# Picks turned among the sums computed ahead, the gate build on VectorE alone, squares added on VectorE in two norms, and a last expert group over four banks

## What was changed

It makes six edits. (1) In the output projection VectorE adds the squares of seven channel pairs into one, so that the sum over channels takes 4 chunks of TensorE and not 16. (2) The last three halves of the `w_ada` product and one turned row move from the projection to behind the sum of squares, and the query projection opens by quarters of its channels. (3) The second and third tile of picks are turned before the last 32 and the last 8 of the matmuls computed ahead. (4) VectorE builds all eight one-hot tiles of a group, GpSimd none, and its loop over the groups is written out. (5) The last expert group runs its first four channel blocks over four banks: six of eight expert blocks each before the last weights are there, then the other two; later blocks rotate over four banks too. (6) In the final norm VectorE adds half of the squares, ScalarE multiplies by the norm weight, and VectorE then multiplies four channel blocks at once by the root.

```diff
@@ scalar, output projection and second norm @@
-                if j % 2 and j < KC // 2 - 1:
+                if j in (1, 3):
                     ada_out(ADA_BEFORE + ADA_MIXER + j // 2, j // 2 % 2)
             root(vb[:, 0, 0:T], D, stat_ready, 2)
+            ada_out(ADA_TILES - 2, 0)
             for c in range(4):
                 normed_hi(c, 4, m_a2, mods[:, 3 * KC + 4 * c:3 * KC + 4 * c + 4, :])
+            last_mods(ADA_LAST - 2)
             ada_out(ADA_TILES - 1, 1)
@@ sync @@
+                if j < KC // 2 - 1:
+                    load_last(j)
+            load_opening(Q_WQ, 0, w_q_d)
+            load_opening(Q_WQ, 1, w_q_d)
+            load_last(2 * ADA_LAST - 1)
@@ tensor, output projection and second norm @@
-                if j:
-                    square_sum(j - 1, j == 1, False)
-                ada_quad(ada_last, ADA_BEFORE + ADA_MIXER + j // 2, j // 2 % 2, j % 2)
-                if j % 2 == 0 and j:
+                if j < 5:
+                    last_half(j)
+                if j in (2, 4):
                     turn_row(ADA_BEFORE + ADA_MIXER + j // 2 - 1, (j // 2 - 1) % 2)
-            square_sum(KC // 2 - 1, False, True).then_inc(stat_ready, 1)
-            pe.wait_ge(h_half, 3)
+            pe.wait_ge(sq_added, KC // 2 - 1)
+            for k in range(2):
+                pe.matmul(vb[:, 0, 0:T], ones, hF[:, k, :], start=(k == 0), stop=False)
+            pe.wait_ge(sq_ready, KC // 2 + 1)
+            for k in range(KC - 2, KC):
+                last = pe.matmul(vb[:, 0, 0:T], ones, hF[:, k, :], start=False, stop=(k == KC - 1))
+            last.then_inc(stat_ready, 1)
+            for h in range(5, 2 * ADA_LAST):
+                last_half(h)
+            turn_row(ADA_TILES - 2, 0)
...
-            open_quad(pe, Q_WQ, 0, 2 * (CT + 12 + KC // 2))
+            for quarter in range(2):
+                pe.wait_ge(h_half, 4 + quarter)
+                for s in range(4):
+                    open_quarter(pe, Q_WQ, s, quarter, 2 * (CT + 12 + KC // 2))
@@ tensor, picks @@
-            for c in range(AHEAD_TOPK // 2 * KC, AHEAD_TOPK * KC):
+            for c in range(AHEAD_TOPK // 2 * KC, (AHEAD_TOPK - 2) * KC):
                 ahead(c)
             turn_picks(1)
+            for c in range((AHEAD_TOPK - 2) * KC, AHEAD_TOPK * KC - KC // 2):
+                ahead(c)
             turn_picks(2)
+            for c in range(AHEAD_TOPK * KC - KC // 2, AHEAD_TOPK * KC):
+                ahead(c)
@@ vector, gate build @@
-            with dve.Fori(0, G_GROUPS // 2) as i:
-                for b in range(2):
-                    g = 2 * i + b
-                    dve.wait_ge(g_ready, g + 1)
-                    for t in range(8 - ON_POOL):
-                        dve.tensor_scalar(one1[b][:, t, :], iota, i1T[:, bass.ds(8 * g + t, 1)],
-                                          gT[:, bass.ds(8 * g + t, 1)], ALU.is_equal, ALU.mult)
...
+            for g in range(G_GROUPS):
+                b = g % 2
+                dve.wait_ge(g_ready, g + 1)
+                for t in range(8):
+                    c = 8 * g + t
+                    dve.tensor_scalar(one1[b][:, t, :], iota, i1T[:, c:c + 1], gT[:, c:c + 1], ALU.is_equal, ALU.mult)
@@ gpsimd, gate build @@
-            for g in range(G_GROUPS):
-                pool.wait_ge(g_ready, g + 1)
-                for t in range(8 - ON_POOL, 8):
-                    c = 8 * g + t
-                    last = pool.tensor_scalar(one1[g % 2][:, t, :], iota, i1T[:, c:c + 1], gT[:, c:c + 1],
-                                              ALU.is_equal, ALU.mult)
-                last.then_inc(one_pool_ready, 1)
-                if g % 4 == 1 and g > 4:
-                    keep_block(g // 4 - 1)
-            keep_block(TBLKS - 1)
+            for blk in range(TBLKS):
+                keep_block(blk)
@@ vector, output projection @@
                     residual(j, b, 4 * (Q_OUT + j) + 8)
+                    dve.wait_ge(sq_ready, j + 1)
+                    dve.wait_ge(sq_added, j - 1)
+                    dve.tensor_tensor(hF[:, 0:2, :], hF[:, 0:2, :], hF[:, bass.ds(2 * j - 2, 2), :], ALU.add) \
+                        .then_inc(sq_added, 1)
@@ tensor, last expert group and final norm @@
+            q = Q_PEER + NK - 12
+            pe.wait_ge(w_ready, PP * NG - 1)
+            for c in range(4):
+                pe.wait_ge(vb_free, KC * (NG - 1) + min(c, 1) + 1)
+                pe.wait_ge(lo_ready, 4 * q + c + 5)
+                v_blocks(q, c, 1, c, 0, GI - 2)
             pe.wait_ge(w_ready, PP * NG)
-            for c in range(KC):
-                v_unit(Q_PEER + NK - 12 + c // 4, NG - 1, c, 1)
-
-            for k in range(KC):
+            for c in range(4):
+                v_blocks(q, c, 1, c, GI - 2, GI).then_inc(unit_used, 1)
+            for c in range(4, KC):
+                pe.wait_ge(vb_free, KC * (NG - 1) + c - 1)
+                pe.wait_ge(lo_ready, 4 * (q + c // 4) + c % 4 + 5)
+                v_blocks(q + c // 4, c, 1, c % 4, 0, GI).then_inc(unit_used, 1)
+
+            for k in range(2):
+                pe.wait_ge(sq_added, KC // 2 + k)
+                pe.matmul(zb[:, 0, 0:T], ones, sq[:, 4 * k, :], start=(k == 0), stop=False)
+            for k in range(8, KC):
                 if k % 4 == 0:
                     pe.wait_ge(sq_ready, KC // 2 + 2 + k // 4)
-                last = pe.matmul(zb[:, 0, 0:T], ones, sq[:, k, :], start=(k == 0), stop=(k == KC - 1))
+                last = pe.matmul(zb[:, 0, 0:T], ones, sq[:, k, :], start=False, stop=(k == KC - 1))
@@ vector and scalar, final norm @@
+                if c in (9, 13):
+                    k = c - 9
+                    dve.wait_ge(sq_ready, KC // 2 + 2 + k // 4)
+                    mark(dve.tensor_tensor(sq[:, k:k + 2, :], sq[:, k:k + 2, :], sq[:, k + 2:k + 4, :], ALU.add))
+                    settle()
+                    dve.tensor_tensor(sq[:, k, :], sq[:, k, :], sq[:, k + 1, :], ALU.add).then_inc(sq_added, 1)
...
-            for k in range(KC):
-                last = dve.scalar_tensor_tensor(fin[:, k, :], x2[:, k, :], vecs[:, V_GF + k:V_GF + k + 1], rs[:, :],
-                                                ALU.mult, ALU.mult)
+            for k in range(4):
+                dve.wait_ge(fin_scaled, k + 1)
+                rows = fin[:, 4 * k:4 * k + 4, :]
+                dve.tensor_tensor(rows, rows, over(rs[:, :], 4), ALU.mult).then_inc(y_ready, 1)
...
+                for c in range(4 * k, 4 * k + 4):
+                    last = act.activation(fin[:, c, :], x2[:, c, :], ACT.Copy, scale=vecs[:, V_GF + c:V_GF + c + 1])
+                last.then_inc(fin_scaled, 1)
```

More of the change, by code:

```diff
@@ L119, in batches_at @@
     return [i for i in range(NGT // 8) if chunk_unit(32 * i + 31) + delay == n]
-ON_POOL = 2
 ZB = TS + DS
@@ L389, in layer_kernel @@
         one_ready = sem("one_ready")
-        one_pool_ready = sem("one_pool_ready")
         g_ready = sem("g_ready")
@@ L419, in layer_kernel @@
         x2_ready = sem("x2_ready")
+        fin_scaled = sem("fin_scaled")
+        sq_added = sem("sq_added")
         y_ready = sem("y_ready")
@@ L485, in open_unit, with open_quarter @@
             last.then_inc(unit_used, 1)
+        def open_quarter(pe, q0, s, quarter, tile):
+            if quarter == 0:
+                pe.wait_ge(z_free, tile + s + 1)
+                pe.wait_ge(lo_ready, 4 * q0 + s + 5)
+            for j in range(4 * quarter, 4 * quarter + 4):
+                w_h, w_l = hi[s][:, j * P:(j + 1) * P], lo[s][:, j * P:(j + 1) * P]
+                pe.matmul(zb[:, s, 0:T], w_h, act_hi[:, j, :], start=(j == 0), stop=False)
+                pe.matmul(zb[:, s, 0:T], w_h, act_lo[:, j, :], start=False, stop=False)
+                last = pe.matmul(zb[:, s, 0:T], w_l, act_hi[:, j, :], start=False, stop=False)
+            if quarter:
+                last.then_inc(unit_used, 1)
         def open_quad(pe, q0, half, tile):
@@ L535, in load_proj @@
             def load_proj(q0, count, w_d):
-                load_opening(q0, 0, w_d)
-                load_opening(q0, 1, w_d)
                 with sp.Fori(2, count) as j:
@@ L564, in _, with load_last @@
             load_ada_beside(ADA_BEFORE, ADA_MIXER, Q_OUT)
+            def load_last(h):
+                n = ADA_BEFORE + ADA_MIXER + h // 2
+                for k in range(4 * (h % 2), 4 * (h % 2) + 4):
+                    if h >= 2:
+                        sp.wait_ge(ada_used, 8 * n - 8 + k + 1)
+                    sp.dma_start(ada_last[k][:, :], w_ada_d[n, k]).then_inc(tile_here[k], 16)
             for j in range(KC // 2):
@@ L960, in _ @@
             for j in range(KC // 2):
-                if j > 1 and j % 2:
+                if j in (3, 5):
                     last_mods(j // 2 - 1)
@@ L1035, in _ @@
             gate_exp(1)
-            for i in range(AHEAD_TOPK // 2 + 1, AHEAD_TOPK):
+            for i in range(AHEAD_TOPK // 2 + 1, AHEAD_TOPK - 2):
                 ahead_out(i)
@@ L1039, in _ @@
             gate_exp(2)
```

(64 more changed lines are left out.)

## What the kernel has to compute

```python
def _peer(h, wq, keys, u_tab, v_tab):          # cut: one block of tokens
    q = (tb @ wq).reshape(TOK_BLOCK, PEER_HEADS, 2, PEER_DK)
    s = jnp.einsum('thpd,hpkd->thpk', q, keys).astype(jnp.float32)
    sv, si = lax.top_k(s, PEER_TOPK)
    cand = (sv[:, :, 0, :, None] + sv[:, :, 1, None, :])
    fv, fi = lax.top_k(cand, PEER_TOPK)
    i1 = jnp.take_along_axis(si[:, :, 0], fi // PEER_TOPK, axis=-1)
    i2 = jnp.take_along_axis(si[:, :, 1], fi % PEER_TOPK, axis=-1)
    eid = (i1 * PEER_NKEYS + i2)
    g = jax.nn.softmax(fv, axis=-1)
    hid = jax.nn.gelu(jnp.einsum('td,ted->te', tb, u_tab[eid]), approximate=False)
    return jnp.einsum('te,ted->td', g * hid, v_tab[eid])

def _finish(x, mods, ...):
    mix = jnp.concatenate([conv_y, a], axis=-1) @ w_out
    x = x + (1.0 + mods[2]) * mix
    h = _rmsnorm(x, norm2_g) * (1.0 + mods[4]) + mods[3]
    return x + (1.0 + mods[5]) * _peer(h, peer_wq, peer_keys, peer_u, peer_v)
# y = _rmsnorm(x, final_g)
```

## Where the time went without the edit

| what | us |
|---|---|
| median of 3 runs | 2378.07 (2377.19 to 2378.66) |
| profiled execution, its own time | 2380.66 |
| its span in the trace | 2378.8 |
| TensorE busy in the span | 2246.9 (94%) |
| stretch 882 to 968: TensorE, VectorE, ScalarE, GpSimd busy | 78.13, 80.83, 55.68, 72.63 of 86.00 |
| stretch 655 to 675: TensorE busy | 5.55 of 20.00, granted clock 0.67 |
| stretch 2297 to 2356: TensorE busy | 46.41 of 59.00, granted clock 0.94 |
| stretch 2356 to 2379: TensorE busy | 6.93 of 23.00 |
| final multiply of VectorE, 16 instructions | 6.95 |

### One profiled run, no edit

The page is one execution under the profiler, slowest core; times in us unless marked ns, Lnnn a source line. Parts: engine busy times, 40 slices in busy tenths (PEclk is TensorE's granted clock), DMA queues, the critical chain, the costliest instruction groups (busy, mean ns, idle before and its releaser), DMA issues.

```text
span 2378.8 us, 38341 instructions
## 1 busy us (share of the span) xinstructions
PE 2246.9 (94%) x14756; PEld 1951.2 (82%) x14756; DVE 1645.4 (69%) x2954; ACT 925.0 (39%) x1035; POOL 369.8 (16%) x316
## 2 busy tenths in 40 slices
PE   7899999879979989899999999999999999999986
PEld 2498888458969988789998888888888888889985
DVE  1269787344357779677887787777877777766775
ACT  1333323433343217544444344343443443444432
POOL 1053000300000008400111212122112222110000
PEclk9999999879989999999999999999999999999998
DMA  9978767958634453677878898898988989877652
GB/s 380 375 271 284 265 252 247 398 187 310 234 133 142 151 169 164 246 232 230 273 280 319 320 346 319 336 340 323 344 316 322 344 326 345 281 268 270 207 176 93
DMA packets 152114, 643.40 MB, mean 270 GB/s; under 512 B 16720, under 2 KB 17104, under 8 KB 133648
## 3 DMA queue, kind: packets, MB, share of 16 engines
q1 hardware_dynamic: 122112, 444.65, 53.5%
q0 software_dynamic: 28400, 187.90, 20.3%
q10 hardware_dynamic: 1440, 8.56, 0.9%
HBM read 618.05 MB, written 22.99 MB: 269 GB/s over the span
## 4 chain that ended last, share of the span: by engine, by line
PE 82%; DVE 6%; DMA 5%; ACT 2%; POOL 2%; issue 1%; SPq 0%; DVEq 0%; ACTq 0%
PE vb L1527 17%; PE zb L1510 15%; PE vb L1529 7%; PE zb L1512 7%; PE zb L503 5%; PE zb L505 5%; PE zb L504 5%; DMA ada_first<-in_w_ada 3%; PE vb L1550 3%; PE vb L1539 2%; PE zb L1472 2%; PE vb L1176 2%; POOL one L709 1%; PE zb L482 1%; PE vb L1492 1%
## 5 line engine op out<-in xcount | busy, mean ns | idle before, releaser
L460 ACT ACTIVATE hi<-raw 128x1024 fp32r<-128x1024 f32 x624 | 659.3, 1059 | 1023.3 <-PE vb L1527 363.0
L469 DVE TENSOR_TENSOR lo<-raw,hi 128x1024 fp32r<-128x1024 f32 x624 | 763.4, 1228 | 324.0 <-ACT hi L460 316.1
L1510 PE MATMUL zb<-act_hl,hi 128*128 128x448 f32 x1792 | 576.8, 376 | 3.4 <-DVE lo L469 3.4
L1527 PE MATMUL vb<-w_rest,hi 128*128 128x448 f32 x1536 | 519.7, 377 | 0.0
L1512 PE MATMUL zb<-act_hl,lo 128*128 128x224 f32 x1680 | 444.3, 264 | 0.0
L1510 PEld LDWEIGHTS zb<-act_hl,hi 128*128 128x128 f32 x1792 | 334.8, 188 | 53.6 <-issue 25.5
L1529 PE MATMUL vb<-w_rest,lo 128*128 128x224 f32 x1280 | 341.7, 267 | 0.0
L1512 PEld LDWEIGHTS zb<-act_hl,lo 128*128 128x128 f32 x1680 | 320.8, 191 | 5.1
L1527 PEld LDWEIGHTS vb<-w_rest,hi 128*128 128x128 f32 x1536 | 291.1, 190 | 22.3
L503 PE MATMUL zb<-act_hl,hi 128*128 128x288 f32 x960 | 287.1, 299 | 0.0
L504 PE MATMUL zb<-act_hl,hi 128*128 128x288 f32 x960 | 282.7, 295 | 0.0
(11 more groups left out here) (267 smaller groups left out, 2728.7 us busy)
## 6 DMA issues: line engine op xcount, KB each, us to landing
raw<-in_v SPq DMA_DIRECT2D x256, 512.0 KB
raw<-in_u SPq DMA_DIRECT2D x224, 512.0 KB
raw<-in_w_in SPq DMA_DIRECT2D x80, 512.0 KB
ada_first<-in_w_ada SPq DMA_DIRECT2D x64, 512.0 KB, 8.7
ada_mid<-in_w_ada SPq DMA_DIRECT2D x64, 512.0 KB, 5.2
ada_in<-in_w_ada SPq DMA_DIRECT2D x32, 512.0 KB, 9.5
raw<-in_w_out SPq DMA_DIRECT2D x32, 512.0 KB
ada_last<-in_w_ada SPq DMA_DIRECT2D x32, 512.0 KB, 7.7
```

What stands on the lines that cost most here:

```text
L460: act.activation(hi[s][:, :], raw[s][:, :], ACT.Copy).then_inc(hi_ready, 1)
L469: dve.tensor_tensor(lo[s][:, :], raw[s][:, :], hi[s][:, :].bitcast(F32), ALU.subtract) \
L1510: last = pe.matmul(zb[:, bank, 0:2 * ND], w_h, act_hl[:, k, :, 0:ND], start=(k == 0), stop=(k == KC - 1))
L1527: last = pe.matmul(vb[:, bank, 0:2 * ND], v_h, w[:, e % 2, :, :], start=(e == 0), stop=(e == GI - 1))
```

## On the chip

The edit saved 1.2% of the run time.

The changed kernel takes 2349.41 us (median of 4 runs, 2347.44 to 2351.02) against 2378.36 us before in the same comparison: a ratio of 0.9879, 95% interval 0.9866 to 0.9891, 29.0 us less. The profiled execution spans 2349.2 us. That is inside the stated range, 9 us above the forecast.

What follows compares the result with a forecast made beforehand. TensorE was taken to bound the kernel nearly everywhere, with gains where it waits in three serial stretches: second norm 15, picks and gates 5, tail 18, together 38 us, so 2340 us, between 2325 and 2356.

Steps and rivals of the forecast that it cites:

- the price of a one-hot tile: Gate build: VectorE takes over 56 one-hot tiles, expected near 0.2 us per tile without GpSimd beside it and without loop registers.
- the stretch of picks and gates: Turning picks early and VectorE building all one-hot tiles, together: the stage shrinks by 5 us net.
- The second norm: From output projection to query projection: moved w_ada work, fewer square chunks and opening by quarters, together 15 us less.
- The first two terms: Second norm: w_ada halves and a turned row moved into TensorE's wait, about 6.8 us; twelve square chunks fewer, about 6.5 us.
- the third term: Second norm: opening the query projection by quarters starts the queries 2 us sooner.
- Picks turned early: Before the gate build: earlier turning fills TensorE's waits of 4.52 and 4.2 us, about 7 us.
- The tail: Last expert group and final norm: 20 us less, minus 2 for new waits on ScalarE, so 18 us.
- The waits at every second channel block: Last expert group: seven TensorE waits of 0.86 us go away with four banks, 7 us.
- Six square chunks fewer: Final norm: six fewer chunks in the sum of squares give 3 us.
- The final multiply: End of the kernel: the wider multiply saves 1.5 us of its 6.95.
- The other side: Rival: one-hot tiles cost their full 0.383 us, late loads and ScalarE eat most other gains; 2385 us, chance of slower 0.02.

## Review

### Why the prediction was right in direction and 9 us too low

**The main cause.** The kernel got faster by 29.0 us (ratio 0.9879) because TensorE's waits in three serial stretches were filled or removed. Undoing the four-bank last expert group alone cost 15.4 us. Undoing all edits of the second norm cost 12.1 us, and turning the picks late again 10.4 us. Against these stands one edit that costs time: with two one-hot tiles of eight given back to GpSimd the kernel took 2337.78 us, 11.6 us less than the changed kernel's 2349.41. With the 3.3 us that the two traces show for the final norm, which no run undid by itself, these add up to 15.4 + 12.1 + 10.4 + 3.3 - 11.6 = 29.6 us. That the sum comes so near to 29.0 is partly luck. In the traces of the changed kernel and of the four runs that keep its second norm, the end of the output projection alone lies between 640.4 and 645.8 us, ahead of all that sets these five apart, so each difference is sure only to 2 or 3 us. The stretches of the two profiled executions give 12.5 + 8.0 - 8.7 + 14 + 3.3 = 29.1 us.

**The step that missed: the price of a one-hot tile.** VectorE took over 56 one-hot tiles from GpSimd. The prediction put down 0.2 us per tile once GpSimd stood still and the loop was written out, and 5 us less for the stretch of picks and gates. No row of the trace before shows 0.2: it has 49.8 us of busy time for 168 tiles, 0.30 each. Nor do the 5 us follow from it: 224 tiles at 0.2 are 44.8 us, 5 us below the 49.8, and the 7 us of the earlier picks would come on top. At its own price the forecast would have been about 2333 us, so a part of the small error of the sum is luck. In the changed kernel's timeline eight tiles and one comparison run like this:

```profile
862.60 2.14 DVE L2112 TENSOR_SCALAR one<-consts,i1T,gT 128x128 f32<-128x128 f32 x8
864.65 1.22 DVE L2113 TENSOR_TENSOR one<-consts,i2T 128x1024 f32<-128x1024 f32 x1
865.79 2.14 DVE L2112 TENSOR_SCALAR one<-consts,i1T,gT 128x128 f32<-128x128 f32 x8
```

The comparison starts 2.05 us after the first tile, so a tile costs 0.256 us, and a group 3.19 us at best. The 28 groups took 91.6 us, 3.27 each. In the build of before, with six tiles in the loop and GpSimd beside it, the fastest groups were already at that price:

```profile
906.93 1.63 DVE L2054 TENSOR_SCALAR one<-consts,i1T,gT 128x128 f32<-128x128 f32 x6
908.48 1.22 DVE L2056 TENSOR_TENSOR one<-consts,i2T 128x1024 f32<-128x1024 f32 x1
```

1.55 us for six is 0.258 each. Over the whole build, with 1.14 us taken off for each comparison, a tile came to 0.30 us before, waits included, 0.29 with the share given back to GpSimd, and 0.27 with GpSimd idle. So neither the loop nor GpSimd had been making the tiles much dearer. With the share given back and the loop written out the kernel took 2337.7 us, and with the loop 2337.78. The 56 tiles cost 56 x 0.256 = 14.3 us of VectorE, the engine that is the limit there, and GpSimd's standing still gave back about 3 of them: the build took 91.6 us, and 80.4 with the share given back (82.9 in the kernel before). The gain of 8 us from the earlier picks was eaten, and the stretch stayed level at +0.7 us by the traces where 5 us less had been forecast.

**The second norm: right mechanism, 2.5 us too much.** Forecast 15 us: 6.8 for the moved w_ada work, 6.5 for the squares, 2 for opening the queries by quarters. Measured 12.5 by the traces, 12.1 when undone. The first two terms held in sum: the projection ended 12.6 us earlier, against 13.3. But the gap from the last product of the projection to the first of the queries grew from 18.8 to 20.9 us, where the third term had it 2 us shorter. At its start TensorE waits 4.69 us for VectorE's last addition, a wait that the prediction did not have, where before one w_ada half of 1.92 us ran inside a shorter one. Behind it the first four square instructions take 2.29 us, at a granted clock of 0.50; the last four of before took 1.24 us at 1.00. So the sum of squares is done 9.2 us after the projection and not 6.2. Behind that sum the gap is 0.95 us shorter, 11.7 us and not 12.65. The activations of the two quarters are ready when these end, at 661.5 and 664.7 us:

```profile
660.17 1.36 DVE L1717 TENSOR_TENSOR act_hl<-hF,act_hl 128x1152 fp32r<-128x1152 f32 x1 [1.49 <-ACT act_hl L815]
663.37 1.35 DVE L1717 TENSOR_TENSOR act_hl<-hF,act_hl 128x1152 fp32r<-128x1152 f32 x1
```

The last w_ada load lands so late that its product and the turned row hold TensorE until 663.82. By halves it would have had to wait for 664.7, so by an estimate from these rows opening by quarters was worth 0.9 us and not 2. About 2 us came back as clock: from the first query product to the first sum ahead it took 126.1 us before, where these products followed each other at 0.24 us for the first 4.5 us, at a granted clock of 0.50, and 124.1 us now, where they follow at 0.13 us almost from the start, at 1.00. With the squares alone put back on TensorE the kernel took 2354.17 us, 4.8 more, but its four runs go from 2349.09 to 2362.57 us; how the gain divides between the squares and the moved work stays open.

**Picks turned early: right.** Forecast 7 us. The stretch from the first sum computed ahead to VectorE's first one-hot tile became 8.0 us shorter; with the old order put back it was 7.7 us longer again, and the median 10.4 us, of which about 2.5 had arisen ahead of this stretch. It filled two waits of 4.5 and 4.2 us.

**The tail: right in sum, 17.4 us measured against 18.** The last expert group took 14 us less (15.4 when undone): 24 of its expert blocks ran in the old wait of 7.78 us, and the granted clock over the group rose from 0.94 to 1.00. The waits at every second channel block were six with 4.8 us together, where the prediction counted seven with 7 us. Two new waits came, 0.36 and 1.49 us, both on VectorE, where it had put 2 us down for ScalarE. Six square chunks fewer gave 2.9 us. The final multiply takes 5.17 us and not 6.95, but the end comes 7.8 us behind it instead of 6.4, so it gave about 0.4 us and not 1.5.

**What the error is made of.** The second norm fell short by 2.5 us, picks and gates by 5.7 and the tail by 0.6; that is 8.8 of the 9.4 us.

**The other side did not come.** The rival had the kernel end at 2385 us, with each one-hot tile at its listed duration of 0.383 us. In the changed kernel's trace the durations of neighbouring tiles overlap: eight with a mean of 0.344 us pass in 2.14 us. The pace of their starts is what counts, and that was 0.256 us.

On moving work between the two engines, the Trainium skill, Perfetto Trace Analysis, section Optimizing Scalar/DVE Operations, says that since they share a port, offloading between VectorE and GpSimd might not help. Here it did help: with two tiles of eight on GpSimd the kernel was 11.6 us faster, although a GpSimd tile took 1.19 us on average beside VectorE.

### What to carry to other kernels

Price an operation by the distance between the starts of its neighbours, in a run of equal operations, and not by its duration or by what it ought to cost alone. Before work is pulled back from a slow helper engine onto the one that limits a stage, compare what the helper takes over (here 14.3 us) with what it disturbs (here about 3 us). Loop registers that are shorter than the operation cost nothing here (69 ns against 0.256 us). Work that is moved into a wait of TensorE needs its loads in time: here four of them came late, and the last held the queries back by 2.3 us. Spare banks let a group start before its last operand is there.

### What was not expected of the hardware

VectorE's pace for a 128x128 one-hot tile is 0.256 us and for a 128x1024 comparison 1.14 us. A line through the two has 0.99 ns per element and 0.13 us fixed, an estimate only, since the two differ in operation. The Trainium skill, Perfetto Trace Analysis, section Optimizing Scalar/DVE Operations, states about 60 ns of busy overhead for VectorE on SBUF. The estimate is about twice that, but no run here times one operation at two sizes, so none shows the overhead by itself.

GpSimd's copy of a gate block took 447 ns on average in the kernel before and 989 ns in the changed one, where VectorE built all tiles alone, and ScalarE then waited 6.5 us for it in total. With two tiles of eight given back to GpSimd it took 513 ns. Why it is slower is not shown. Those waits of ScalarE did not hold up VectorE, which never idled in the build.
